# Expert blocks of one, two and four experts, early gathers, and a norm spread among softmax groups

## What was changed

The 64 experts now stand in 32 blocks: the first four by number and eight of the fullest alone, 28 in pairs of 64 rows, and the 24 least full four to a block with 32 rows each. Each expert of a block has its own column group of TensorE, as wide as its rows. All four early gathers are issued at once, into two buffers of their own beside the two that are used in turn, and the eighteen table entries follow without waits between them. For the last block alone, the down matmuls of the block before go ahead of its gate-up. The steps of the shared expert begin at block 8, not 13. The retention norm is cut into steps, one after each of the first softmax groups; the gate's silu goes ahead of the decay exponentials on ScalarE, and the square root comes after the softmax group 5.

```diff
+    blocks = [[(n, P)] for n in range(PRE)]
+    wide, half, quarter = iter(range(PRE, 12)), iter(range(12, 40)), iter(range(40, E))
+    for kind in (2, 1, 2, 4, 2, 1, 2, 4, 2, 1, 2, 4, 2, 1, 2, 1, 2, 4, 2, 1, 2, 4, 2, 1, 2, 4, 2, 1):
+        if kind == 1:
+            blocks.append([(next(wide), P)])
+        elif kind == 2:
+            blocks.append([(next(half), 64), (next(half), 64)])
+        else:
+            blocks.append([(next(quarter), 32) for _ in range(4)])
...
-SHARED_AT = {13 + 2 * n: (n // 4, n % 4) for n in range(4 * TILES)}
-SHARED_LOAD, NORM_LOAD = 6, 36
+SHARED_AT = {8 + 2 * n: (n // 4, n % 4) for n in range(4 * TILES)}
+SHARED_LOAD, NORM_LOAD = 5, 29
...
+            def gather_of(b):
+                if b < PRE:
+                    return (xg + [gateb[:, 0, :], gateb[:, 1, :]])[b], first_gathered[b], 16
+                return xg[b % 2], gathered[b % 2], 16 * ((b - PRE) // 2 + 1)
...
+            def block_tiles(b):
+                loads, sizes = block_loads(b), [rows for r, rows in BLOCKS[b]]
+                w = min(sizes)
+                of_tile = [n for n, rows in zip(loads, sizes) for _ in range(rows // w)]
+                return [(n, w * i, w) for i, n in enumerate(of_tile)]
...
                 def gate_up(b):
 
                     loads = block_loads(b)
-                    w = P // len(loads)
                     pe.wait_ge(xT_ready, b + 1)
                     if b > 1:
                         pe.wait_ge(hid_ready, b - 1)
                     for n in loads:
                         pe.wait_ge(ring_ready[gu_slot(n)], 16 * gu_loads(n))
                     for k in range(KD):
-                        for i, n in enumerate(loads):
-                            ins = pe.matmul(psum[b % 2][w * i:w * i + w, :], xT[:, k, w * i:w * i + w], ring_view(gu_slot(n))[:, k, :],
+                        for n, r, w in block_tiles(b):
+                            ins = pe.matmul(psum[b % 2][r:r + w, :], xT[:, k, r:r + w], ring_view(gu_slot(n))[:, k, :],
                                             start=(k == 0), stop=(k == KD - 1))
                     ins.then_inc(gu_full, 1)
...
                 for b in range(NB):
                     if b < 2:
                         emptied(b)
+                    if b == NB - 1:
+                        down_rows(b - 1)
                     gate_up(b)
                     if b + 1 < NB:
                         turn_rows(b + 1)
-                    if b:
+                    if 0 < b < NB - 1:
                         if b == 1:
                             emptied(5, 6)
                         down_rows(b - 1)
...
+                def retention_norm(step):
+                    if step == 0:
+                        link(dve.tensor_reduce(mean, ov, AX.X, ALU.add))
+                        link(dve.tensor_scalar(mean, mean, 1.0 / HD, None, ALU.mult))
+                    elif step == 1:
...
+                    elif step == 8:
+                        dve.wait_ge(gate_ready, 1)
+                        dve.tensor_tensor(h[:, :, QA:QA + 256], o2, h[:, :, GA:GA + 256], ALU.mult).then_inc(ya_written, 1)
...
                     if g:
                         weigh(g - 1)
+                        retention_norm(g - 1)
...
                     if g < 2:
                         late_rows(g + 2)
+                    if g == 5:
+                        act.wait_ge(var_ready, 1)
+                        act.activation(var, var, ACT.Sqrt).then_inc(root_ready, 1)
...
-                gather(0)
-                gather(1)
+                for b in range(PRE):
+                    gather(b)
                 pool.wait_ge(table_empty, 16)
                 pool.wait_ge(entries_ready, 1)
                 for j in range(TILES * TOPK):
                     pool.indirect_dma_start(slots, bass.IndirectOffsetOnAxis(ap=place_i[:, j:j + 1], axis=0),
                                             entry[:, j, :], None, bounds_check=P * NCOL - 1, oob_is_err=False
                                             ).then_inc(entries_sent, 16)
-                    if j in (7, 15):
-                        b = 2 + j // 8
-                        pool.wait_ge(xT_full, b - 1)
-                        gather(b)
```

More of the change, by code:

```diff
@@ L40, in plan_blocks @@
 def plan_blocks():
[L44 to L54, removed]
+    blocks = [[(n, P)] for n in range(PRE)]
[7 more added lines that the diff above has]
+            blocks.append([(next(quarter), 32) for _ in range(4)])
+    assert all(next(left, None) is None for left in (wide, half, quarter))
     return blocks
@@ L59 @@
 NB = len(BLOCKS)
-LOADS = [r for b in BLOCKS for r in b]
+LOADS = [r for b in BLOCKS for r, rows in b]
 BLOCK_OF = [n for n, b in enumerate(BLOCKS) for r in b]
@@ L138, in constants @@
     for n, b in enumerate(BLOCKS):
-        for i, r in enumerate(b):
-            cap[r], row[r], col[r] = P // len(b), P // len(b) * i, n
+        for i, (r, rows) in enumerate(b):
+            cap[r], row[r], col[r] = rows, sum(other for _, other in b[:i]), n
     put("cap", cap[:, None])
@@ L426, in build @@
             gathered, scattered = [sem("gathered0"), sem("gathered1")], [sem("scattered0"), sem("scattered1")]
+            first_gathered = [sem(f"first_gathered{b}") for b in range(PRE)]
             xT_full, xT_ready, gu_full, silu_done, hid_ready = (
@@ L955, in turn_rows @@
                 def turn_rows(b):
-                    pe.wait_ge(gathered[b % 2], 16 * (b // 2 + 1))
+                    rows_in, landed, count = gather_of(b)
+                    pe.wait_ge(landed, count)
                     if b:
@@ L960, in turn_rows @@
                     for k in range(KD):
-                        ins = pe.transpose(psum[2 + k // 4][:, P * (k % 4):P * (k % 4) + P], xg[b % 2][:, P * k:P * k + P], ident)
+                        ins = pe.transpose(psum[2 + k // 4][:, P * (k % 4):P * (k % 4) + P], rows_in[:, P * k:P * k + P], ident)
                     ins.then_inc(xT_full, 1)
@@ L998, in down_rows @@
                         for k in range(2):
-                            for i, n in enumerate(loads):
-                                ins = pe.matmul(psum[5 + f][w * i:w * i + w, :], hT[b % 2][:, k, w * i:w * i + w],
+                            for n, r, w in block_tiles(b):
+                                ins = pe.matmul(psum[5 + f][r:r + w, :], hT[b % 2][:, k, r:r + w],
                                                 down[n % ND][:, k, CH * f:CH * f + CH], start=(k == 0), stop=(k == 1))
@@ L1213, in _ @@
                 ov = oA.rearrange("p t h d -> p (t h) d")
+                o2 = oA.rearrange("p t h d -> p t (h d)")
                 tv = tmp.rearrange("p (g d) -> p g d", d=HD)
[L1215 to L1226, removed]
@@ L1227, in _ @@
-                link(dve.tensor_tensor(o2, o2, gn[:, 256:512].unsqueeze(1).to_broadcast([P, TILES, 256]), ALU.add))
-                dve.wait_ge(gate_ready, 1)
-                dve.tensor_tensor(h[:, :, QA:QA + 256], o2, h[:, :, GA:GA + 256], ALU.mult).then_inc(ya_written, 1)
+                def retention_norm(step):
[3 more added lines that the diff above has]
+                    elif step == 1:
+                        link(dve.tensor_tensor(ov, ov, mean.unsqueeze(2).to_broadcast([P, 12, HD]), ALU.subtract))
+                    elif step == 2:
+                        link(dve.tensor_tensor(tv, ov, ov, ALU.mult))
+                    elif step == 3:
+                        link(dve.tensor_reduce(var, tv, AX.X, ALU.add))
+                        dve.tensor_scalar(var, var, 1.0 / HD, EPS, ALU.mult, ALU.add).then_inc(var_ready, 1)
+                    elif step == 5:
+                        dve.wait_ge(root_ready, 1)
+                        link(dve.reciprocal(var, var))
+                        link(dve.tensor_tensor(ov, ov, var.unsqueeze(2).to_broadcast([P, 12, HD]), ALU.mult))
+                    elif step == 6:
+                        dve.wait_ge(gn_loaded, 32)
+                        link(dve.tensor_tensor(o2, o2, gn[:, 0:256].unsqueeze(1).to_broadcast([P, TILES, 256]), ALU.mult))
+                    elif step == 7:
+                        link(dve.tensor_tensor(o2, o2, gn[:, 256:512].unsqueeze(1).to_broadcast([P, TILES, 256]), ALU.add))
+                    elif step == 8:
+                        dve.wait_ge(gate_ready, 1)
+                        dve.tensor_tensor(h[:, :, QA:QA + 256], o2, h[:, :, GA:GA + 256], ALU.mult).then_inc(ya_written, 1)
@@ L1485, in _ @@
                 for b in range(NB):
+                    if b == NB - 1:
+                        rows_out(b - 1)
                     hidden(b)
-                    if b:
+                    if 0 < b < NB - 1:
                         rows_out(b - 1)
@@ L1603, in _ @@
                         high_win(n + 1, 1)
+                act.wait_ge(h_dve, h_on_dve)
+                act.activation(h[:, :, GA:GA + 256], h[:, :, GA:GA + 256], ACT.Silu).then_inc(gate_ready, 1)
                 act.wait_ge(lg_ready, 1)
@@ L1628, in _ @@
```

(7 more changed lines are left out.)

## The computation

```python
def retention_readout(o, gate, gn_g, gn_b):
    mu = jnp.mean(o, -1, keepdims=True)
    var = jnp.mean(jnp.square(o - mu), -1, keepdims=True)
    on = merge_heads((o - mu) * lax.rsqrt(var + GN_EPS)) * gn_g + gn_b
    return (on * jax.nn.silu(gate.astype(jnp.float32))).astype(gate.dtype)

def moe_ffn(h, w_router, b_router, w_gu, w_down, w_sgu, w_sdown):
    ...
    def expert_block(args):
        tok, e = args
        gu = x[tok] @ w_gu[e]                    # 1024 x 512 a expert
        return (jax.nn.silu(gu[:, :D_EXPERT]) * gu[:, D_EXPERT:]) @ w_down[e]   # 256 x 1024
    ...
    routed = jnp.zeros_like(x).at[buf_tok].add(out.reshape(n_slots, dm) * buf_w[:, None].astype(x.dtype))
    sgu = x @ w_sgu
    shared = (jax.nn.silu(sgu[:, :D_SHARED]) * sgu[:, D_SHARED:]) @ w_sdown
    return (routed + shared).reshape(b, l, dm)
```

## Where the time went without the edit

| | before |
|---|---|
| median of 3 runs | 2076.38 us |
| lowest, highest | 2073.79, 2079.16 us |
| profiled execution, its own time | 2074.37 us |
| its span | 2072.3 us |
| granted TensorE clock, mean | 0.892 |
| busy: PE, PEld | 82%, 42% |
| busy: DVE, ACT, POOL | 29%, 16%, 11% |
| moved by the DMA engines, mean | 278 GB/s |

### Profiler output for the unedited kernel

One profiled execution on the slowest core, in us unless ns is written; L12 is line 12 of the kernel. 1 busy time (PEld: TensorE's weight loads), 2 busy tenths in 40 slices (PEclk: granted clock), 3 DMA queues, 4 the chain that ended last, 5 costly groups with the idle time before them and its releaser, 6 DMA issues. The chain is left out here.

```text
span 2072.3 us, 19838 instructions
## 1 busy us (share of the span) xinstructions
PE 1692.1 (82%) x7193; PEld 875.9 (42%) x7193; DVE 593.9 (29%) x1190; ACT 340.2 (16%) x668; POOL 227.5 (11%) x228
## 2 busy tenths in 40 slices
PE   3897888779798999997348969887897989999953
PEld 1685563534333343342117746545433333433421
DVE  1525324621111111111615353255211111111116
ACT  0322341101110111010012224411110100101100
POOL 0000000141111111110000000002311111111100
PEclk8898699689899999999659987987898999999986
DMA  7634318179999999995475343171799999999944
GB/s 294 188 119 145 135 37 307 57 262 369 422 410 416 402 393 424 405 402 208 183 272 158 127 175 124 51 320 67 255 401 422 413 396 410 401 422 386 415 168 175
DMA packets 119282, 576.95 MB, mean 278 GB/s; under 512 B 46252, under 2 KB 48828, under 8 KB 78088
## 3 DMA queue, kind: packets, MB, share of 16 engines
q1 hardware_dynamic: 93992, 534.38, 64.9%
q0 software_dynamic: 25120, 41.13, 5.4%
q10 hardware_dynamic: 64, 0.07, 0.0%
HBM read 573.53 MB, written 48.81 MB: 300 GB/s over the span
## 5 line engine op out<-in xcount | busy, mean ns | idle before, releaser
L975 PE MATMUL bank<-ring,arena_a 128*64 128x512 f32 (+1 forms) x2048 | 592.3, 621 | 92.6 <-DMA ring<-in_w_expert_gu 89.0
L975 PEld LDWEIGHTS bank<-ring,arena_a 128*64 128x64 f32 (+1 forms) x2048 | 216.7, 156 | 424.1 <-issue 424.1
L1000 PE MATMUL bank<-arena_b,arena_a 128*64 128x512 f32 (+1 forms) x704 | 237.3, 604 | 2.7 <-DVE arena_a L1475 2.7
L1466 DVE SCALAR_TENSOR_TENSOR arena_a<-arena_a,slot_w,bank 128x256 f32<-128x256 f32 x80 | 38.5, 481 | 589.7 <-ACT arena_a L1703 583.0
L1758 POOL DMA_INDIRECT scratch_y<-arena_a,slot_idx x80 | 80.4, 1005 | 889.8 <-DVE arena_a L1483 889.2
L1703 ACT ACTIVATE arena_a<-bank 128x256 f32<-128x256 f32 x80 | 30.7, 384 | 889.8 <-PE bank L975 889.8
L1482 DVE COPY arena_a<-bank 128x512 f32<-128x512 f32 x80 | 55.3, 692 | 316.6 <-PE bank L1000 316.6
L760 PE MATMUL bank<-win_hi,xmT_hi 128*128 128x512 f32 (+1 forms) x288 | 110.0, 382 | 27.3 <-DVE arena_a L1122 24.6
L1000 PEld LDWEIGHTS bank<-arena_b,arena_a 128*64 128x64 f32 (+1 forms) x704 | 78.7, 154 | 101.4 <-issue 98.2
L1000 PE MATMUL bank<-arena_a 128*64 128x512 f32 (+1 forms) x320 | 116.4, 597 | 0.0
L761 PE MATMUL bank<-win_hi,xmT_lo 128*128 128x512 f32 (+1 forms) x288 | 110.5, 384 | 0.0
(11 more groups left out here) (263 smaller groups left out, 1710.2 us busy)
## 6 DMA issues: line engine op xcount, KB each, us to landing
ring<-in_w_expert_gu SPq DMA_DIRECT2D x128, 2048.0 KB, 18.7
arena_b<-in_w_expert_down SPq DMA_DIRECT2D x88, 1024.0 KB, 21.3
ring<-in_w_mod SPq DMA_DIRECT2D x24, 2048.0 KB, 7.7
arena_a<-in_w_expert_down SPq DMA_DIRECT2D x40, 1024.0 KB, 19.8
ring<-in_w_in SPq DMA_DIRECT2D x10, 2048.0 KB, 13.2
ring<-in_w_out SPq DMA_DIRECT2D x4, 2048.0 KB, 8.3
ring<-scratch_y SPq DMA_DIRECT2D x4, 2048.0 KB, 10.8
ring<-scratch_y SPq DMA_DIRECT2D x8, 1024.0 KB, 17.1
```

The lines of the kernel that those rows point to most:

```text
L975: ins = pe.matmul(psum[b % 2][w * i:w * i + w, :], xT[:, k, w * i:w * i + w], ring_view(gu_slot(n))[:, k, :], start=(k == 0), stop=(k == K ...
L1000: ins = pe.matmul(psum[5 + f][w * i:w * i + w, :], hT[b % 2][:, k, w * i:w * i + w], down[n % ND][:, k, CH * f:CH * f + CH], start=(k == 0 ...
```

## Timing with the edit

Run time went up by 3.9%.

| | before | after |
|---|---|---|
| median of 4 runs | 2077.77 us | 2160.34 us |
| lowest, highest | 2073.79, 2084.35 us | 2156.36, 2162.34 us |
| ratio | | 1.0389, 95% interval 1.0364 to 1.0414 |
| span of the profiled execution | 2072.3 us | 2158.9 us |
| granted TensorE clock, mean | 0.892 | 0.831 |

A forecast was written before the change was run, and what follows sets the result against it. Weight transfers were taken to set the pace of the expert stage. From 2076 us, plus 75 for pauses, less 13 for the norm and 20 for gaps, came 2118 us; the prediction was 2115 us, range 2055 to 2165.

The forecast's parts named there:

- That transfers, not TensorE, bound the stage: Expert stage: weight transfers set the pace at 416 GB/s; eight blocks fewer save TensorE some 13 us each, off the path.
- That four column groups run side by side: Expert stage gate-up: column groups run side by side, so a block of four costs about the same, 7.5 us.
- That the transfers pause at each block of four: Expert stage: transfers stand still 5 to 7.5 us at each block of four, six a layer, say 75 us in all.
- That the low clock after the wait lengthens the gate-up: Expert stage: after a wait a block of four's gate-up begins at clock 0.50 and takes nearer 10 than 7.5 us.
- That 33 us come back elsewhere: Given back: 13 us from the retention norm in two layers, an estimated 20 us from gaps in the expert stage.
- The norm among the softmax groups: Ahead of the first softmax group: TensorE's idle time of about 6.5 us goes, 13 us in two layers.

## Review

### Why the prediction had the right sign and half the size

The main cause of the loss: a block of four experts needs all four gate and up slots of the ring before its first matmul and gives none back before its last, so the weight transfers, which set the pace of the expert stage, stop for 12.1 us at each of twelve such blocks, 144.7 us in the two layers. With the same blocks done as two halves, of which the first begins with two of the four loads, the kernel took 2031.59 us instead of 2160.34, below the 2079.48 of the kernel before in the same comparison, although TensorE was busy with these blocks nearly twice as long (101.0 instead of 54.2 us a layer). With the halves kept, but none begun before all four loads had landed, it took 2151.08 us, with pauses of 12.6 us. With the plan of 40 blocks put back and all other parts of the change kept it took 2044.12 us.

The steps of the forecast of 2115 us, which had 39 us more than before where 83 were measured:

- That transfers, not TensorE, bound the stage: held. Eight blocks fewer in each layer took 154.5 us of matmul time off TensorE in the whole kernel (1692.1 to 1537.6 us, 9.7 us a block where the forecast had some 13) and shortened neither expert stage; and the blocks done in halves cost TensorE 47 us a layer more than undivided ones in a kernel that was 129 us faster.
- That four column groups run side by side, so that a block of four costs what a pair does: held. At full clock its gate-up took 7.1 us, as that of a pair and of a single expert. The Trainium skill, TensorEngine Tiling (Array Packing), section When to Use Tiling, puts a left-hand side of 32 columns down as fourfold column tiling; the trace agrees, with 64 matmuls of a block of four in 7.1 us and 16 of a single expert in 7.0.
- That the transfers pause at each block of four: held. How long, failed: it was forecast as the gate-up less one down load still queued, 7.5 or 10 less 2.5 us, and so 5 to 7.5 us, 75 us in all; it was 12.1 us, 144.7 us in all. Three parts of that sum were left out or taken wrongly, as the first block of four of the second layer shows. When its gate-up began at 1583.8 us, the queued down load was all but through: the DMA engines did 0.7 us more, not 2.5. In the 4 us ahead of that they had already lost 0.6 us, as their share ran down from 0.98 to below 0.5. And after the gate-up's end at 1593.6 us the first of four loads was issued only at 1594.8 us and the transfers were back at full share only about 1598 us, which lost 2.4 us. With the gate-up of 9.8 us that is 0.6 + 9.8 - 0.7 + 2.4, about 12 us. The forecast took 2.5 us off the gate-up, where 2.3 us came on top of it.
- That the low clock after the wait lengthens the gate-up: held, and its share is small. With matmuls of no use put into TensorE's wait until shortly before each block of four, all twelve gate-ups took 7.1 us instead of 9.0 on average, and the pauses still lasted 10.7 us; the clock was 16 to 24 us of 144.7.
- That 33 us come back elsewhere (13 from the norm, 20 from gaps in the transfers): the sign held, the size of the second term failed. The expert stages got 94.5 us longer with 144.7 us of pauses, so that 50 us came back in them. Outside the pauses the DMA engines stood idle about 16 us less at the two ends, where the last block is now a single expert with the down matmuls of the block before ahead of its gate-up, about 9 us less in the first 100 us, and about 16 us less in between; they were also busy for about 8 us less. Which edit did which of these was not isolated. All parts but the block plan together gain 35 us, by the run with the plan put back. That more came back than forecast hid part of the first error: 70 us too little for the pauses would by itself have put the forecast further off than the 45 us it was.
- The norm among the softmax groups, put at 13 us: 9.2 us came back ahead of the first expert stage and nothing ahead of the second (449.6 to 450.0 us between the stages). From the retention's state matmuls, the last ahead of the softmax groups, to the first gate-up the kernel became 12.8 us shorter in the first layer and 4.8 us in the second. But the retention ahead of them, from the first turning of the heads to those matmuls, became longer: 37.7 to 41.1 us and 37.5 to 42.1 us, at a granted clock of 0.76 and 0.75 instead of 0.84 and 0.85. That the gate's silu now stands ahead of the decay exponentials on ScalarE is not the reason: the run with the plan of 40 blocks put back keeps that order, and there the stretch took 37.7 and 37.6 us, at 0.84 and 0.85; the run with the halves begun after all four loads keeps it too, with 37.7 us in both layers. What held the clock down was not found.

The page of the kernel after already shows the mark of such a fault: dips that recur in the line of the very engines that should be saturated. The Trainium skill, Perfetto Trace Analysis, section Optimization Strategy, reads consistent bubbles on such an engine as a possible lack of buffers for the next tile. The trace agrees: twelve pauses of 10.8 to 13.2 us, and at the first one of the second layer no weight load issued for 33 us.

### What to carry to other kernels

Count a ring's slots in units of what one step holds: a step that takes the whole ring turns the overlap of loads and work off for its full length, however little work it is and however idle the engine that does it. Price the pause as the step's time plus what is lost as the transfers run dry and start again, not as the step's time less what may still be queued: here 12.1 us for a step of 9.0 us, and 10.7 us for one of 7.1 us. To merge small steps on the engine that is not the bottleneck gains little by itself: with the blocks of four in halves the kernel was 12.5 us faster than with the 40 blocks of before and all else alike. Split the merged step so that it starts with half of the ring still loading, which cost TensorE 47 us a layer here and took 129 us off the whole kernel.

### What had not been expected of the hardware

Matmuls without use in a wait helped only where they reached its end. With eighteen of them early in the wait ahead of each block of four, TensorE's granted clock had fallen to 0.50 again when the block began: at the first block of the second layer the last of them ended at 1571.2 us and the gate-up began at 1577.6 us. In ten of the twelve blocks the gate-up's 64 matmuls then took 8.4 to 9.9 us; in the two whose wait was filled up to its last 0.5 us or less they took 7.1. With the idle matmuls spread so that all twelve waits were filled up to their last 1.3 us or less, they took 7.1 us each time.
